# Three banks for the key units, one late copy of the fox outputs, and eps and forget rows as products over 128 rows

## The diff under test

Key units take their banks from (4, 5, 3) in turn instead of (4, 5), so a unit waits for the key norm of three units before; the transposed weights keep one bank (2) instead of two, and wait for the copy of the pair before. The eps product of `key_means` and the forget product of `pair_scores` run over all 128 rows of `c_rows`, with zeros in the weights where rows don't count; `c_rows` is therefore written only after the first key mean. The two copies of the forget columns move from VectorE to ScalarE. VectorE copies the four fox outputs at once and late, and splits the queries earlier. In a pair of differential scores the two full products stand before the two of 64 rows. Forget chunks follow one value chunk later, the transposed queries come three chunks sooner, and the sub keys' load changes place with one weight load.

```diff
--- before.py
+++ after.py
@@ -155,6 +155,7 @@
         head_hot = sb_at("head_hot", [P, PAIRS, P], sk_at + SEQ * 4, at[0], F32R)
+        eps_hot = sb_at("eps_hot", [P, P], sk_at + 3 * SEQ * 4, at[0], F32R)
         own_c = sb_at("own_c", [HEADS, 2, OWN], sk_at + 2 * SEQ * 4, at[0])
@@ -315,7 +316,8 @@
         QYT_BANK, Y_BANKS, GATE_BANKS, PLE_BANK = 6, (7, 4), (0, 1), 6
-        S_BANKS, PT_BANK, PROJ_BANK, MEAN_BANK, O_BANK = (0, 1), 2, 4, 6, 7
+        S_BANKS, PT_BANK, PROJ_BANKS, MEAN_BANK, O_BANK = (0, 1), 2, (4, 5, 3), 6, 7
+        SUB_BANK = 4
         F_BANK, Q_BANK, C_BANK, QT_BANK = 0, 1, 0, 7
@@ -336,6 +338,10 @@
             return n if n < PAIRS else PAIRS + 2 * (n - PAIRS) + g
+
+        def proj_bank(u):
+
+            return PROJ_BANKS[(u - K_UNIT) % 3]
@@ -449,11 +455,11 @@
-                sp.wait_ge(k_mean, 2 * PAIRS)
-                sp.dma_start(sk[:].rearrange("p k s c n -> p (k s c n)"), sub_keys).then_inc(sk_in, 16)
                 low_made(sp, BLOCKS - 1)
...
                 sp.dma_start(w_query1[:].rearrange("p c s n -> p (c s n)"), w_query[1]).then_inc(wquery_in[1], 16)
+                sp.wait_ge(k_mean, 2 * PAIRS)
+                sp.dma_start(sk[:].rearrange("p k s c n -> p (k s c n)"), sub_keys).then_inc(sk_in, 16)
@@ -481,7 +487,10 @@
                 pool.wait_ge(filled, 5)
-                nc.gpsimd.memset(head_hot[OWN:P, 0, :].bitcast(F32), 1.0).then_inc(ones_ready, 1)
+                nc.gpsimd.memset(head_hot[:].bitcast(F32), 0.0).then_inc(ones_ready, 1)
+                nc.gpsimd.memset(eps_hot[:].bitcast(F32), 0.0).then_inc(ones_ready, 1)
+                pool.wait_ge(ones_ready, 3)
+                nc.gpsimd.memset(eps_hot[OWN:P].bitcast(F32), 1.0).then_inc(ones_ready, 1)
@@ -491,7 +500,7 @@
-                pool.wait_ge(ones_ready, 2)
+                pool.wait_ge(ones_ready, 4)
                 low_part(K_BLOCK)
@@ -596,18 +605,18 @@
-                    own = banks[:, PROJ_BANK + u % 2, :]
+                    own = banks[:, proj_bank(u), :]
                     if u < VD_UNIT:
...
                     if c == 0:
-                        if u < K_UNIT + 2:
-                            pe.wait_ge(v_out, u - K_UNIT + 1)
-                        elif u - 2 < VD_UNIT:
-                            pe.wait_ge(k_ready, u - 2 - K_UNIT + 1)
+                        if u < K_UNIT + 3:
+                            pe.wait_ge(v_out, (1, 2, TILES)[u - K_UNIT])
+                        elif u - 3 < VD_UNIT:
+                            pe.wait_ge(k_ready, u - 3 - K_UNIT + 1)
                         else:
-                            pe.wait_ge(v_out, u - 2 - 2 * PAIRS + 1)
+                            pe.wait_ge(v_out, u - 3 - 2 * PAIRS + 1)
                     pe.wait_ge(lo_made, b - K_BLOCK + 1)
@@ -635,11 +644,12 @@
                         pe.wait_ge(eps_rows, 2)
-                        pe.wait_ge(ones_ready, 2)
+                        pe.wait_ge(ones_ready, 4)
                         pe.wait_ge(hot_ready, 1)
                     else:
+                        pe.wait_ge(c_low, 1)
                         pe.wait_ge(k_ln, n)
-                    nc.tensor.matmul(banks[:, MEAN_BANK, :], head_hot[OWN:P, 0, :], c_rows[OWN:P, :], start=True,
+                    nc.tensor.matmul(banks[:, MEAN_BANK, :], eps_hot[:], c_rows[:], start=True,
                                      stop=False)
@@ -655,28 +665,30 @@
                             pe.wait_ge(c_moved, 3)
+                            pe.wait_ge(c_low, 1)
                             pe.wait_ge(q_ready, 6)
...
-                        nc.tensor.matmul(banks[:, S_BANKS[n % 2], :], head_hot[0:LOW_AT + HEADS, n, :],
-                                         c_rows[0:LOW_AT + HEADS, :], start=False, stop=True).then_inc(s_done, 1)
+                        nc.tensor.matmul(banks[:, S_BANKS[n % 2], :], head_hot[:, n, :], c_rows[:],
+                                         start=False, stop=True).then_inc(s_done, 1)
                         return
...
                     for g in range(2):
-                        s = slice(g * HEAD, (g + 1) * HEAD)
                         pe.wait_ge(k_low_rows, 2 * m + g + 1)
...
                                          stop=False)
+                    for g in range(2):
+                        s = slice(g * HEAD, (g + 1) * HEAD)
                         nc.tensor.matmul(banks[:, S_BANKS[g], :], q_low[s, m, :], k_parts[s, g, :], start=False,
...
-                    if n >= 2:
-                        pe.wait_ge(pT_ready, n - 1)
+                    if n:
+                        pe.wait_ge(pT_ready, n)
                     else:
@@ -685,10 +697,10 @@
                             if n < PAIRS:
-                                t = nc.tensor.transpose(banks[:, PT_BANK + n % 2, i * P:(i + 1) * P], weights_of, ident)
+                                t = nc.tensor.transpose(banks[:, PT_BANK, i * P:(i + 1) * P], weights_of, ident)
                             else:
                                 out_at = i * P + g * OWN
-                                t = nc.tensor.matmul(banks[:, PT_BANK + n % 2, out_at:out_at + OWN], weights_of,
+                                t = nc.tensor.matmul(banks[:, PT_BANK, out_at:out_at + OWN], weights_of,
                                                      diag[:, s % 2, :], start=True, stop=True)
@@ -715,7 +727,7 @@
                     if i == 0:
-                        pe.wait_ge(o_out, PAIRS)
+                        pe.wait_ge(o_out, 1)
                     for n in range(PAIRS, 2 * PAIRS):
@@ -760,8 +772,8 @@
                 after(K_UNIT + 2, 3, key_means, 1)
-                after(K_UNIT + 2, 7, own_forget)
-                after(K_UNIT + 2, 7, turn_queries)
+                after(K_UNIT + 2, 3, own_forget)
+                after(K_UNIT + 2, 4, turn_queries)
                 for n, (score_at, turn_at, values_at) in enumerate(FOX_AT):
@@ -779,7 +791,9 @@
                     value_chunk(c)
-                    forget_chunk(c)
+                    if c:
+                        forget_chunk(c - 1)
+                forget_chunk(CHUNKS - 1)
                 for u in range(K_UNIT, UNITS):
@@ -1036,12 +1050,18 @@
+                def own_forget_copies():
+
+                    act.wait_ge(f_step, 7)
+                    nc.scalar.copy(own_c[:], fz[:, 2, SEQ - 1:OWN_AT - 1:-1].unsqueeze(1).to_broadcast(
+                        [HEADS, 2, OWN])).then_inc(c_ready, 1)
+
                 def key_squares(n):
...
                     for squares in (k_sq, k_hi):
-                        nc.scalar.activation(squares[:], banks[:, PROJ_BANK + n % 2, :], ACT.Square).then_inc(k_squared, 1)
+                        nc.scalar.activation(squares[:], banks[:, proj_bank(K_UNIT + n), :], ACT.Square).then_inc(k_squared, 1)
@@ -1073,12 +1093,13 @@
                         high_part(b)
+                    if n == 0:
+                        own_forget_copies()
                     if n == 1:
                         query_squares()
+                        query_inverse()
                     if n < 2 * PAIRS:
                         key_inverse(n)
-                    if n == 1:
-                        query_inverse()
                     if n == 2:
@@ -1195,7 +1216,7 @@
                         dve.wait_ge(o_done, PAIRS)
-                    bank = PROJ_BANK + u % 2 if t >= TILES else VF_BANKS[t]
+                    bank = proj_bank(u) if t >= TILES else VF_BANKS[t]
                     nc.vector.tensor_scalar(v_sb[:, t % TILES, :], banks[:, bank, :], rstd[:, t % TILES:t % TILES + 1],
@@ -1289,13 +1310,12 @@
                 dve.wait_ge(f_step, 7)
-                nc.vector.tensor_scalar(c_rows[0:HEADS], fz[:, 2, :], -1.0, None, ALU.mult).then_inc(c_ready, 1)
-                dve.wait_ge(c_ready, 1)
+                dve.wait_ge(k_mean, 1)
+                nc.vector.tensor_scalar(c_rows[0:HEADS], fz[:, 2, :], -1.0, None, ALU.mult).then_inc(c_high, 1)
+                dve.wait_ge(c_high, 1)
                 nc.vector.scalar_tensor_tensor(out=c_rows[LOW_AT:LOW_AT + HEADS], in0=fz[:, 2, :], scalar=-1.0,
                                                in1=c_rows[0:HEADS].bitcast(F32), op0=ALU.mult,
-                                               op1=ALU.subtract).then_inc(c_ready, 1)
-                for half in range(2):
-                    nc.vector.tensor_copy(own_c[:, half, :], fz[:, 2, SEQ - 1:OWN_AT - 1:-1]).then_inc(c_ready, 1)
+                                               op1=ALU.subtract).then_inc(c_low, 1)
@@ -1349,7 +1369,7 @@
                         dve.wait_ge(s_done, n - 1)
-                    nc.vector.tensor_tensor(kT[:, n % 2, :], banks[:, PROJ_BANK + n % 2, :], k_ri[:],
+                    nc.vector.tensor_tensor(kT[:, n % 2, :], banks[:, proj_bank(K_UNIT + n), :], k_ri[:],
                                             ALU.mult).then_inc(k_ready, 1)
@@ -1432,11 +1452,12 @@
                     nc.vector.tensor_copy(pT[:, n % PAIRS].rearrange("p i t -> p (i t)"),
```

(35 more changed lines are left out.)

## What the kernel has to compute

```python
n = rms_norm(x, mix_norm)
qf, kf, vf, f_logit, qd, kd, vd = split(n @ w_in)
qf, kf = rms_norm(qf), rms_norm(kf)              # per head of 64
cf = cumsum(log_sigmoid(f_logit + b_f))
logit = einsum(qf, kf) * 64**-0.5 + cf[t] - cf[s]     # fox
o_f = softmax(mask(logit)) @ vf
smap = lambda q, k: softmax(mask(einsum(q, k) * 32**-0.5 + rel_bias))
o_d = (smap(qd1, kd1) - lam * smap(qd2, kd2)) @ vd    # differential
h = x + concat(o_f, rms_norm(o_d) * (1 - lambda_init)) @ w_out
s = einsum(rms_norm(h) @ w_query, sub_keys)      # then top 16 of 16 x 16
h = h + sum(gelu(xb . expert_in[idx]) * g * expert_out[idx])
h = h + sigmoid(rms_norm(h) @ w_gate) * (p @ w_ple)
```

## Baseline

| what | value |
|---|---|
| time, median of 3 runs | 398.95 us (398.31 to 399.58) |
| time of the profiled execution | 400.63 us |
| its span on the slowest core | 398.8 us (cores 394.0 to 398.8) |
| busy over the span | PE 68%, VectorE 53%, GpSimd 31%, ScalarE 26% |
| PE busy in 80 to 90, 90 to 100, 100 to 110, 110 to 120 us | 10.00, 6.34, 9.47, 8.16 us |
| granted clock in the same stretches | 1.00, 0.66, 1.00, 0.83 |
| DMA share in the same stretches | 0.53, 0.39, 0.44, 0.07 |
| DMA share 140 to 160 us | 0.98 |

### Profiler output for the unedited kernel

One profiled execution on the slowest core, in us unless ns is written; L12 is line 12 of the kernel. 1 busy time (PEld: TensorE's weight loads), 2 busy tenths in 40 slices (PEclk: granted clock), 3 DMA queues, 4 the chain that ended last, 5 costly groups with the idle time before them and its releaser, 6 DMA issues.

```text
span 398.8 us, 5013 instructions; the slowest of 8 cores (394.0 to 398.8 us)
## 1 busy us (share of the span) xinstructions
PE 272.3 (68%) x1882; PEld 148.9 (37%) x1882; DVE 212.2 (53%) x562; ACT 104.5 (26%) x230; POOL 122.9 (31%) x101
## 2 busy tenths in 40 slices
PE   6899999896979999998847246532434333333646
PEld 5688737463647778654421011100101000000322
DVE  2623894533465662019299894469645544444452
ACT  3561543313546520111151121112114000000023
POOL 3003272433244500005317536241534633331000
PEclk9988998996989999999855555555555555555898
DMA  7999497753411099898999999999999999999950
GB/s 165 311 323 342 139 257 227 250 158 95 133 38 53 7 293 330 265 308 289 297 330 343 345 335 348 339 342 347 325 329 348 344 336 343 338 322 347 334 191 28
DMA packets 20503, 105.62 MB, mean 265 GB/s; under 512 B 2752, under 2 KB 4328, under 8 KB 11776
## 3 DMA queue, kind: packets, MB, share of 16 engines
q0 software_dynamic: 9360, 67.11, 49.8%
q1 hardware_dynamic: 11120, 38.20, 31.1%
HBM read 105.03 MB, written 0.27 MB: 264 GB/s over the span
## 4 chain that ended last, share of the span: by engine, by line
PE 42%; DMA 41%; issue 6%; DVE 6%; POOL 3%; ACT 2%; SPq 1%; POOLq 0%; DVEq 0%; ACTq 0%
DMA query_ring<-in_experts,idx 18%; DMA turned_ring<-in_experts,idx 14%; DMA turned_ring<-in_experts,idx_parts 7%; PE banks L794 6%; PE banks L555 5%; PE banks L615 4%; PE banks L616 3%; PE banks L617 3%; PE banks L621 2%; DMA x_raw<-in_x_t 2%; PE banks L631 2%; PE banks L623 2%; PE banks L622 2%; PE banks L691 2%; PE banks L954 2%
## 5 line engine op out<-in xcount | busy, mean ns | idle before, releaser
L528 POOL DMA_INDIRECT first_ring<-in_experts,idx x30 | 36.6, 1221 | 95.0 <-DVE idx L1592 46.5
L954 PE MATMUL banks<-first_ring,spread 128*32 128x256 f32 x240 | 31.6, 618 | 44.5 <-DVE spread L1654 44.4
L1644 DVE CUSTOM_DVE_ANT_0 first_ring<-x_dup,first_ring 128x1024 f32<-128x1024 f32 x30 | 36.6, 1223 | 27.1 <-DMA first_ring<-in_experts,idx 27.1
L491 POOL TENSOR_TENSOR w_lo<-w_raw,w_hi 128x1024 fp32r<-128x1024 f32 x12 | 28.9, 2419 | 69.8 <-ACT w_hi L973 69.8
L1133 ACT ACTIVATE act_z<-z 128x1 f32<-128x1 f32 x64 | 12.8, 203 | 130.9 <-DVE z L1644 130.8
L954 PE MATMUL banks<-turned_ring,spread 128*32 128x256 f32 x192 | 24.2, 593 | 32.0 <-DVE spread L1654 32.0
L1644 DVE CUSTOM_DVE_ANT_0 turned_ring<-x_dup,turned_ring 128x1024 f32<-128x1024 f32 x24 | 29.4, 1226 | 25.9 <-DMA turned_ring<-in_experts,idx 25.3
L528 POOL DMA_INDIRECT turned_ring<-in_experts,idx x23 | 25.8, 1123 | 29.5 <-PE banks L954 21.4
L954 PEld LDWEIGHTS banks<-first_ring,spread 128*32 128x32 f32 x240 | 5.9, 138 | 68.0 <-DVE spread L1654 67.3
L615 PE MATMUL banks<-nT_hi,w_hi 128*128 128x512 f32 x64 | 28.7, 448 | 1.4 <-DVE kT L1352 1.4
L954 PE MATMUL banks<-query_ring,spread 128*32 128x256 f32 x80 | 10.8, 634 | 26.5 <-DVE spread L1654 26.5
(11 more groups left out here) (237 smaller groups left out, 537.9 us busy)
## 6 DMA issues: line engine op xcount, KB each, us to landing
w_raw<-in_w_blocks SPq DMA_DIRECT2D x15, 512.0 KB, 8.9
wq_sb<-in_w_q SPq DMA_DIRECT2D x4, 1024.0 KB, 12.3
w_o<-in_w_out SPq DMA_DIRECT2D x4, 1024.0 KB, 10.8
w_query<-in_w_query SPq DMA_DIRECT2D x2, 2048.0 KB, 12.5
w_query_late<-in_w_query SPq DMA_DIRECT2D x2, 2048.0 KB, 14.1
x_sb<-in_x SPq DMA_DIRECT2D x4, 512.0 KB, 11.5
x_raw<-in_x_t SPq DMA_DIRECT2D x3, 512.0 KB, 9.7
w_g_first<-in_w_gate SPq DMA_DIRECT2D x1, 1536.0 KB, 9.0
```

Of the source, the lines that this page charges most:

```text
L491: nc.gpsimd.tensor_tensor(w_lo[:, s, :], w_raw[:, b % RAW_RING, :], w_hi[:, s, :].bitcast(F32), ALU.subtract).then_inc(lo_made, 1)
L528: nc.gpsimd.indirect_dma_start(out=gathered_rows(j, 0, 2 * D), out_offset=None, in_=experts, in_offset=bass.IndirectOffsetOnAxis(ap=idx[:, ...
L954: t = nc.tensor.matmul(banks[quarter(r), Y_BANKS[j // GROUP_PICKS], 0:QUARTER_D], spread[:, j % 2, :], gathered_rows(j, D + r * QUARTER_D, ...
L1644: nc.vector.tensor_tensor_reduce(out=rows_in, in0=x_dup[j // GROUP_PICKS][:], in1=rows_in, scale=1.0, scalar=0.0, op0=ALU.mult, op1=ALU.ad ...
```

## Forecast, written ahead of the run

TensorE was taken to set the pace up to about 165 us, row gathers after some 190 us. Savings of 15.6 to 18.1 us, less 2 for new stops, gave 384.0 us as likeliest, range 379.0 to 390.0.

## Measured

New time over old: 0.9706, so faster.

The changed kernel takes 387.46 us (median of 4 runs, 386.12 to 388.84) against 398.63 us for the kernel before: a ratio of 0.9706, 95% interval 0.9676 to 0.9737, or 11.2 us less. (The quotient of two medians, 0.9720 here, differs a little from the ratio and lies inside its interval; so it is for the experiments.) In some executions of most of these kernels the cores of one die take several per cent longer at a lower granted clock; the times, ratios and rows here leave them out. The profiled execution took 386.12 us, its slowest core (core 2) 384.3 us.

A forecast was written before the change was run, and what follows sets the result against it.

The forecast's parts named there:

- new stops: Attention: 2 us taken off the sum, as the turned weights have one bank and the key norm waits for ScalarE's copies.
- VectorE's program order: Attention: TensorE stands 7.2 us, mostly because VectorE stood 6.28 us at a copy; 5 to 6.5 us expected back.
- The low clock: After the two long stops products take 0.63 us instead of 0.40; 5 to 6 us more if the stops go.
- The row shapes: Products over 64 rows: 3.6 us from eight key means and four fox scores, about 1 us from grouped differential scores.
- The stops: TensorE's waits of 2.3, 1.4 and 2.4 us behind VectorE, 1.1 behind spread queries; 5 to 6.5 of 7.2 us back.
- the single bank for the transposed weights: Key units: with the forget copies, 2 us stops in each of eight and low clock, ending at 402 us; slower: 0.03.
- After the attention: After some 190 us row gathers set the pace; attention savings should move the end almost one for one.
- The forget products one chunk later: Forget products: may save 1 us of the 1.6 us that TensorE waited for their weights.

## Afterwards

### Why the prediction was right, and which term of it was off

The prediction was 384.0 us (379 to 390), from a sum of 15.6 to 18.1 us less 2 us for new stops; the time fell by 11.2 us, to 387.46 us. Direction and range hold, and so does the largest part of the mechanism; the sum, with the 2 us off, was 2.4 to 4.9 us too large.

**The main cause: VectorE's program order.** The prediction said that VectorE stood 6.28 us for the first pair's output product, that the masked maximum, the weights of pair 2 and a key norm queued behind that wait, and that TensorE stopped for them. The new order alone, put into the kernel before, took 390.66 us against 400.50 (ratio 0.9748 of the change's 0.9706): TensorE's idle time between the first key unit and the output projection fell from 7.2 to 1.9 us. With the old order put back into the changed kernel it took 394.2 us (ratio 0.9845). So the order is worth 2.5% put in first and 1.4% put in last; all the other edits together are worth 1.6% without it and 0.4% beside it. The late copy alone, without the other moves of the list, took 395.5 us, over half of the order's gain: the largest source, as predicted, but not the whole.

**The low clock: right in kind, some 2 us too large.** It said 5 to 6 us if the stops go, from 6.7 us of work at half clock behind the first stop and 5 to 6 us behind the second. The trace of before has 6.8 and 3.4 us, 5.1 us of loss; the second reading was too long. With the order alone no half clock was left; the changed kernel has 1.7 us of it, so 3.4 us came back. The granted clock there: after stops of 1.06 and 1.22 us close together it went from 1.00 (2.4 GHz) to 0.50 (1.2 GHz) for 6.8 us, with products of 0.63 us in place of 0.39. Not every such pair of stops did that: on cores 0 and 5 the same two stops left the clock at 1.00, and it fell for 3.4 us only after the next two, 12 us later. The Trainium skill, "TensorE: Matmul & The Clock Gate", Why this matters for your kernels, says that idle gaps between bursts of matmuls make the throughput drop. The trace of core 2 agrees with that, but the page speaks of a longer single gap than either of these; the measurement decides.

**The row shapes: right in TensorE's time, wrong in what they bring.** It said 3.6 us for twelve products and about 1 us for the differential scores. TensorE's own time fell by 5.6 us in the changed kernel, and by 5.1 us with the full rows alone. But the full rows alone took 399.99 us against 400.50 (ratio 1.0004, interval 0.9973 to 1.0036), and the changed kernel without them had the same ratio as with them (0.9705 and 0.9706, each within 0.5%). This was the step that failed: the prediction added TensorE's savings as if TensorE set the pace through the whole attention. With its products shorter, TensorE came to the differential scores while VectorE's and GpSimd's subtractions met, and stood for them; with the products over part of the rows put back it did not meet that, and its idle time was 0.9 us.

**The stops: the term that was mis-sized.** It said that 5 to 6.5 of 7.2 us come back, less 2 us for new stops. The old ones went, but others took their place, and idle time went only from 7.2 to 5.6 us. The prediction looked for new stops at the single bank for the transposed weights and at the forget copies; the largest came elsewhere, at VectorE's subtraction of the low key rows, the low parts of a differential pair's keys. For the second pair it took 3.61 us in place of 1.40, beside GpSimd's subtractions of the weight blocks, and TensorE waited 1.06 and 1.22 us and then ran at half clock. Shown by runs in both directions: with ScalarE's casts that release GpSimd moved so that its subtractions fell onto VectorE's, the pair took 5.61 us and the kernel 1.2% longer (0.982 for 0.9706); with the casts moved ahead of it they took 1.40 us, the idle time was 2.9 us, the low clock 0.0, and the kernel took 385.1 us (0.9598). TensorE's own time is 106.4 us there, so it keeps what the full rows gave, and no stop for the key rows takes it up; the full rows were not taken out of that kernel, so that their gain reaches the time there is argued, not shown. The Trainium skill, "SBUF — State Buffer", SBUF: two separate sides, says that VectorE instructions with two SBUF inputs and GpSimd's that read SBUF share one pair of ports, held by whichever starts first for its whole instruction. By that rule each subtraction would begin where a GpSimd instruction ends; the trace agrees to within 0.2 us: each takes 0.69 us alone, and they end some 0.5 us after GpSimd's ends at 106.55 and 108.33 us.

**After the attention: right.** It said that the gain moves the end almost one for one. The first gather came 12.8 us earlier and the median core ended 12.8 us earlier in the profiled executions, the time 11.2 us.

**The forget products one chunk later** should have saved 1 us. The first key unit started 1.4 us earlier at the median, but it lay between 34.0 and 39.0 us over the cores of both kernels, and kernels that all have this edit started it at 35.6 to 38.2 us: neither shown nor refuted. The third bank, the copies on ScalarE and the earlier turned queries were not run by themselves. With the products over part of the rows put back, the changed kernel holds them beside the new order, and its 0.9705 is within the interval of the order alone, 0.9702 to 0.9794, so beside the new order nothing clear of the noise is shown for them. Beside the old order they are worth 1.6%, in the kernels with full rows (0.9845 against 1.0004): the wait of a unit's first product for a key norm (1.4 us) is gone there too, as it is with the new order alone, so the third bank and the order shorten the same wait. The wait of the first scores for the spread queries (1.1 us) stays with the new order alone and is gone in the changed kernel, with and without the old order.

### What to carry to other kernels

An engine that works through its own list pays for each wait with all that stands behind it: look for an idle time ahead of a small instruction whose result nobody needs yet (here 6.28 us ahead of a copy of 0.23 us), and put that instruction late. Savings on the busiest engine count only up to the slack of the engines that feed it (here 5.1 us of TensorE's own time brought nothing by themselves), so work out for each where its operands are ready, before adding the savings up; two changes that each shorten the same wait don't add. When work moves, look at what then runs at the same time on VectorE and GpSimd: here a pair of VectorE's subtractions in SBUF went from 1.40 to 3.61 us beside GpSimd's, and moving GpSimd's away made the kernel 1.1% faster.

### What the runs showed of the hardware

- A product over 64 rows between full ones, with the one behind it, advances by 0.76 us where two full ones advance by 0.47: fewer rows cost more. The Trainium skill, "TensorE: Matmul & The Clock Gate", Why this matters for your kernels, gives a single product of few rows the time of a full one; here, with 64 rows between full products, the pair is 0.29 us longer, and the measurement decides.
- Two products over 64 rows each, in different halves of the rows, cost together no more than one of them: in this line of the changed kernel's TensorE timeline they have 0.50 us for both, and the next product starts at 122.01 us, 0.43 us after the first of them; one alone advanced by 0.43 us before.

```profile
121.58 0.50 PE L684 MATMUL banks<-k_parts,q_low 64*128 64x512 f32 x2
```

- VectorE's subtraction over 64 x 512 elements took between 0.69 and 1.84 us in the changed kernel, by what GpSimd did beside it.
- A gain in the median core need not reach the time: with the full rows alone the median core was 1.8 us faster (394.6 against 396.4) and the slowest of eight, run by run, 0.5 us (398.2 against 398.7).
